# Compression ahead of the values, key weights laid out by contraction step, and the last columns in three parts

## What was changed

Four things. First, the compression's first product (`compress`) is moved from between the scores of `kw` and `ks` to right behind the queries, ahead of the query transposes and all values; its gelu on DVE and ACT is issued ahead of the `kw` softmax. Second, the weights of four of the five key tiles lie by contraction step, are split in quarters, and release two slots of the weight stream half way through the keys' second half; the fifth tile (`kb`) has its own buffers and is split later. Third, the output and down products end in three column parts (256, 128, 128) where there were two (384, 128). Fourth, behind the output product the rows of the final gain are made ahead of the square sums, and ScalarE's Silu table is warmed ahead of the squares.

```diff
 
 PLACE, FREED_BY = EARLY + list(range(12)), [0] * (len(EARLY) + 12)
 for _u in range(len(STREAM)):
-    if _u == len(Q):
+    if _u == len(Q) + 2 * len(CW1["k"]):
         PLACE += [12, 13, 14]
         FREED_BY += [0] * 3
     PLACE.append(PLACE[_u])
...
-    k.kraw = at("k_w_raw", [P, KTS, DT, P], F32, 150)
-    k.klo = at("k_w_lo", [P, KTS, DT, P], F32R, 150)
-    k.khi = at("k_w_hi", [P, KTS, DT, P], F32R, 182)
+    k.kbraw, k.kblo = at("kb_w_raw", [P, DT, P], F32, 150), at("kb_w_lo", [P, DT, P], F32R, 150)
+    k.kbhi = at("kb_w_hi", [P, DT, P], F32R, 146)
+    k.kraw, k.klo = at("k_w_raw", [P, DT, WHOLE, P], F32, 154), at("k_w_lo", [P, DT, WHOLE, P], F32R, 154)
+    k.khi = [at(f"k_w_hi{h}", [P, DT // 2, WHOLE, P], F32R, kb) for h, kb in enumerate((194, 182))]
...
-        own_cols = (slice(0, 3 * P), slice(3 * P, HALF))
+        own_cols = (slice(0, 2 * P), slice(2 * P, 3 * P), slice(3 * P, HALF))
+        OWN_PARTS = len(own_cols)
         row_halves = [slice(h * HALF // 2, (h + 1) * HALF // 2) for h in range(2)]
         LAST_BANKS = (4, 5, 6, 7, 0, 1)
-        UP_BANKS, OUT_BANKS, DN_BANKS = (3, 7), (2, 4), (0, 7)
+        UP_BANKS, OUT_BANKS, DN_BANKS = (3, 7), (2, 4, 5), (0, 7, 2)
...
+        k_quarters = [(i // 2, slice(2 * i, 2 * i + 2), slice(i % 2 * 2, i % 2 * 2 + 2)) for i in range(DT // 2)]
...
+                        sp.dma_start(k.kbraw[:, :, :], a.wkb).then_inc(s_kv_in, 16)
                         sp.dma_start(k.kraw[:, 0:2], a.wk[:, 0:2]).then_inc(s_kv_in, 16)
...
                     elif j == 8:
-                        sp.wait_ge(s_k, 2)
-                    elif j == 9:
-                        sp.wait_ge(s_k, 4)
+                        sp.wait_ge(s_k, 1)
                     elif j == 10:
-                        sp.wait_ge(s_k, KTS)
+                        sp.wait_ge(s_k, 1 + WHOLE)
+                    elif j == 11:
+                        sp.wait_ge(s_k, 1 + KTS)
                     elif j == 12:
...
+                act.wait_ge(n2.s_sqmm, 2)
+                split_hi(k, act, k.kbhi[:, :], k.kbraw[:, :], s_k_hi)
...
-                values_out(0)
-                values_out(1)
                 act.wait_ge(s_qT, 1)
                 A.activation(k.qT[:, :, :, :].rearrange("p s m i -> p m s i"),
                              bank[6][:, :].rearrange("p (m s i) -> p m s i", m=REP, s=2), ACT.Copy).then_inc(s_qT_out, 1)
-                values_out(2)
-                values_out(3)
+                act.wait_ge(s_gx, 4)
+                A.activation(k.ge[:, 2], k.ge[:, 1], ACT.Tanh, scale=math.sqrt(2 / math.pi)).then_inc(s_th, 1)
+                for tt in range(QT):
+                    values_out(tt)
...
-                act.wait_ge(s_gx, 4)
-                A.activation(k.ge[:, 2], k.ge[:, 1], ACT.Tanh, scale=math.sqrt(2 / math.pi)).then_inc(s_th, 1)
...
                 act.wait_ge(s_own_rows, 2)
                 A.activation(k.own_gate[0][:, :], bank[0][:, :], ACT.Copy).then_inc(s_own_rows_out, 1)
+                A.activation(k.warm[:, :], k.ones[:, :], ACT.Silu)
                 own_squares(0)
-                A.activation(k.warm[:, :], k.ones[:, :], ACT.Silu)
                 act.wait_ge(s_own_rstd, 1)
...
+                dve.wait_ge(s_k_hi, len(k_quarters) + 1)
+                split_lo(V, k.kblo[:, :], k.kbraw[:, :], k.kbhi[:, :], s_k_lo)
...
                     wait_product(dve, CW1["v"][-1])
+                    dve.wait_ge(s_qT, 1)
                     V.tensor_copy(x, bank[5][:, 0:HID_C]).then_inc(s_gx, 1)
...
+                gelu()
                 biased("kw")
                 factor("kw")
-                gelu()
                 biased("ks")
                 factor("ks")
...
                     for c, cols in enumerate(own_cols):
-                        wait_columns(n + 2, c, last)
+                        wait_columns((OWN_PARTS - 1) * n + c + 2, c == OWN_PARTS - 1, last)
                         if c == 0:
-                            dve.wait_ge(s_own_h, 3 * n + 1)
+                            dve.wait_ge(s_own_h, steps + 1)
                         V.tensor_tensor(k.own_t[:, cols], bank[banks[c]][:, 0:cols.stop - cols.start], k.own_gate[n][:, cols], ALU.mult)\
                             .then_inc(s_own_gated, 1)
-                        dve.wait_ge(s_own_gated, 3 * n + c + 2)
+                        dve.wait_ge(s_own_gated, steps + c + 2)
                         V.tensor_tensor(k.own_h[:, cols], k.own_t[:, cols], before[:, cols], ALU.add).then_inc(s_own_h, 1)
...
-                    products = split_terms(k.khi[:, i, kt], k.klo[:, i, kt], k.uh[:, kt, cols], k.ul[:, kt, cols])
+                    if i == WHOLE:
+                        hi, lo = k.kbhi[:, kt], k.kblo[:, kt]
+                    else:
+                        hi, lo = k.khi[kt // (DT // 2)][:, kt % (DT // 2), i], k.klo[:, kt, i]
+                    products = split_terms(hi, lo, k.uh[:, kt, cols], k.ul[:, kt, cols])
                     for j in terms:
                         w, x = products[j]
                         mm = M(bank[i if i < 2 else i + 2][:, start:start + cols.stop - cols.start], w, x,
                                start=(kt == 0 and j == 0), stop=(kt == DT - 1 and j == 2))
-                    if kt == DT - 1 and j == 2 and cols.stop == T:
+                    released = (kt == DT // 2 - 1 and i == WHOLE - 1) or kt == DT - 1
+                    if released and j == 2 and cols.stop == T:
                         mm.then_inc(s_k, 1)
-                whole = KTS - 1
-                pe.wait_ge(s_k_lo, KTS)
+                pe.wait_ge(s_k_lo, len(k_quarters))
...
-                u_own = [k.uo[:, kt] for kt in range(DT)]
-                for kt in range(DT):
-                    keys(whole, kt, slice(SWA0, T))
-                pe.wait_ge(s_uo, DT)
-                project(bank[7], Q, u_own)
-                pe.wait_ge(s_v_lo, 2)
-                token_values(0)
-                token_values(1)
-                pe.wait_ge(s_k_out, 3)
-                pe.wait_ge(s_q_out, 1)
-                for m in range(REP):
-                    mm = nc.tensor.transpose(bank[6][:, m * P:(m + 1) * P], k.q[:, m * P:(m + 1) * P], k.idF[:, :])
-                mm.then_inc(s_qT, 1)
-                token_values(2)
-                token_values(3)
-
-                pe.wait_ge(s_consts, 64)
-                for kt in range(DT):
-                    mm = both_halves(bank[4], k.uo[:, kt], k.wgn[:, kt], 3 * PAIRS, kt == 0, kt == DT - 1)
-                mm.then_inc(s_gn, 1)
-
                 def compress():
 
                     per = SLOT // HID_C
-                    pe.wait_ge(s_v_out, QT)
+                    pe.wait_ge(s_blk, 2)
                     for j in range(CMP_LEN // 2):
                         for c, x in enumerate("kv"):
                             name = CW1[x][j // per]
@@ -1544,13 +1539,36 @@
                             if j % per == per - 1:
                                 mm.then_inc(s_used, 1)
 
+                u_own = [k.uo[:, kt] for kt in range(DT)]
+                pe.wait_ge(s_k_lo, len(k_quarters) + 1)
+                for kt in range(DT):
+                    keys(WHOLE, kt, slice(SWA0, T))
+                pe.wait_ge(s_uo, DT)
+                project(bank[7], Q, u_own)
+                pe.wait_ge(s_k_out, 3)
+                compress()
+                pe.wait_ge(s_q_out, 1)
+                for m in range(REP):
+                    mm = nc.tensor.transpose(bank[6][:, m * P:(m + 1) * P], k.q[:, m * P:(m + 1) * P], k.idF[:, :])
+                mm.then_inc(s_qT, 1)
+                pe.wait_ge(s_v_lo, 2)
+                for tt in range(QT - 1):
+                    token_values(tt)
+                pe.wait_ge(s_gx, 1)
+                token_values(QT - 1)
+
+                pe.wait_ge(s_consts, 64)
+                for kt in range(DT):
+                    mm = both_halves(bank[4], k.uo[:, kt], k.wgn[:, kt], 3 * PAIRS, kt == 0, kt == DT - 1)
+                mm.then_inc(s_gn, 1)
+
                 def scores(b):
                     if b == "kw":
                         pe.wait_ge(s_qT_out, 1)
                         pe.wait_ge(s_v_out, 2)
-                        pe.wait_ge(s_blk, 2)
                     elif b == "ks":
                         pe.wait_ge(s_add, upto("kw"))
+                        pe.wait_ge(s_v_out, QT)
                     elif b == "kb":
                         pe.wait_ge(s_add, upto("ks"))
...
-                        if (b, i) == ("kw", 1):
-                            pe.wait_ge(s_gx, 1)
-                        elif (b, i) == ("kw", 2):
+                        if (b, i) == ("kw", 2):
...
                 scores("kw")
-                compress()
                 scores("ks")
                 turn("kw")
...
-                for c in range(2):
+                for c in range(OWN_PARTS):
                     one_column_part(c, bank[OUT_BANKS[c]], OUT, merged, 4, own_cols)
 
                 def own_sums(n):
-                    for h in range(2):
```

(76 more changed lines are left out.)

## The program it belongs to

```python
def nsa_compress(kraw, pos, w1, w2):
    nc = (S - CMP_LEN) // CMP_STRIDE + 1
    idx = np.arange(nc)[:, None] * CMP_STRIDE + np.arange(CMP_LEN)[None, :]
    blocks = kraw[:, idx] + pos[None, None, :, None, :]
    h = jax.nn.gelu(jnp.einsum('bnlgd,ldh->bngh', blocks, w1))
    return jnp.einsum('bngh,hd->bngd', h, w2)
...
    proj = u @ w_in
    q_n, kv_c, kv_s, kv_w, g_n, q_s, kv_b, g_m = split_cols(proj, IN_SIZES)
...
        u = modulate(h, g_mix[l], sh2, sc2)
        y = hybrid_mixer(u, w_in[l], ...)
        h = h + gt2[:, None, :] * y
        u = modulate(h, g_ffn2[l], sh3, sc3)
        h = h + FFN_RES * gt3[:, None, :] * swiglu(u, w2_gate[l], w2_up[l], w2_down[l])
    return rms_norm(h, g_final)
```

## The kernel as it stood

| | before |
|---|---|
| time, median of 3 runs | 565.09 us |
| the profiled execution: its time / the span of its slowest core | 567.0 us / 565.1 us |
| spans of the 8 cores | 558.8 to 565.1 us |
| PE busy / DVE busy / ACT busy | 550.3 us (97%) / 331.9 us (59%) / 180.4 us (32%) |
| DMA engines' mean busy share, 386.0 to 413.8 us | 0.48 |
| DMA engines' mean busy share, 440.0 to 449.8 us | 1.00 |
| PE's granted clock, 440.0 to 449.8 us | 1.00 |
| PE's granted clock, 554.0 to 565.0 us (PE busy 5.17 of 11.00 us) | 0.92 |

### Its profile

How to read it: one execution, slowest core, us unless ns; L and a number is a source line. 1 busy time by engine, 2 the same in 40 slices (tenths; PEclk the granted TensorE clock), 3 DMA queues, 4 the chain that set the end, 5 groups by cost and what they waited for, 6 DMA issues and landing times.

```text
span 565.1 us, 7065 instructions; the slowest of 8 cores (558.8 to 565.1 us)
## 1 busy us (share of the span) xinstructions
PE 550.3 (97%) x2892; PEld 416.8 (74%) x2892; DVE 331.9 (59%) x522; ACT 180.4 (32%) x281; POOL 28.3 (5%) x52
## 2 busy tenths in 40 slices
PE   7899999999999999999999999999999999999994
PEld 5788888888888888888888888889969545543332
DVE  3899894798568576656757667486460750320003
ACT  4333621223222232312213235227532775211001
POOL 0211000000000000000000000004240000000000
PEclk9799999999999999999999999999999999999999
DMA  8999959566667959467372848634479999999993
GB/s 236 333 332 316 321 179 289 208 181 256 173 224 251 294 186 290 157 187 259 97 276 76 296 165 281 224 148 148 153 221 318 331 334 341 343 340 320 340 339 143
DMA packets 27827, 139.93 MB, mean 248 GB/s; under 512 B 3345, under 2 KB 3985, under 8 KB 17810
## 3 DMA queue, kind: packets, MB, share of 16 engines
q1 hardware_dynamic: 27360, 139.21, 74.1%
q10 hardware_dynamic: 434, 0.26, 0.2%
HBM read 139.19 MB, written 0.26 MB: 247 GB/s over the span
## 4 chain that ended last, share of the span: by engine, by line
PE 80%; issue 12%; DMA 3%; DVE 2%; ACT 1%; SPq 1%; POOLq 0%; POOL 0%; DVEq 0%
PE bank L1284 35%; PE bank L1303 18%; PE bank L1361 7%; PE bank L1470 5%; PE bank L1435 5%; DMA f_raw_first<-in_gu_first 3%; PE bank L1463 3%; PE bank L1321 2%; PE bank L1485 1%; PE bank L1406 1%; PE bank L1609 1%; PE bank L1563 1%; PE bank L1592 1%; DVE minus_max L1162 0%; DVE p_window L1158 0%
## 5 line engine op out<-in xcount | busy, mean ns | idle before, releaser
L1284 PE MATMUL bank<-u_hi,f_hi_gu 128*128 128x512 f32 x288 | 112.0, 389 | 0.0
L1284 PE MATMUL bank<-u_hi,f_lo_gu 128*128 128x512 f32 x288 | 112.0, 389 | 0.0
L1284 PE MATMUL bank<-u_lo,f_hi_gu 128*128 128x512 f32 x288 | 112.0, 389 | 0.0
L969 DVE SCALAR_TENSOR_TENSOR hT<-bank,gate,hT 128x512 f32<-128x512 f32 x80 | 57.4, 747 | 20.5 <-PE bank L1303 20.5
L1284 PEld LDWEIGHTS bank<-u_hi,f_hi_gu 128*128 128x128 f32 x288 | 54.1, 188 | 11.3
L1284 PEld LDWEIGHTS bank<-u_lo,f_hi_gu 128*128 128x128 f32 x288 | 54.1, 188 | 11.2
L1284 PEld LDWEIGHTS bank<-u_hi,f_lo_gu 128*128 128x128 f32 x288 | 54.1, 188 | 11.1
L1470 PE MATMUL bank<-stream_slot,u_own 128*64 128x512 f32 (+1 forms) x288 | 61.1, 571 | 0.7 <-DMA stream_slot<-in_stream 0.3
L1303 PE MATMUL bank<-f_hid_hi,f_hi_dn 128*128 128x512 f32 x144 | 56.1, 390 | 0.1
L1303 PE MATMUL bank<-f_hid_lo,f_hi_dn 128*128 128x512 f32 x144 | 56.0, 389 | 0.0
L1303 PE MATMUL bank<-f_hid_hi,f_lo_dn 128*128 128x512 f32 x144 | 56.0, 389 | 0.0
(11 more groups left out here) (262 smaller groups left out, 784.2 us busy)
## 6 DMA issues: line engine op xcount, KB each, us to landing
stream_slot<-in_stream SPq DMA_DIRECT2D x57, 1024.0 KB, 17.2
ada_ring<-in_w_ada SPq DMA_DIRECT2D x36, 512.0 KB, 11.5
ada_extra<-in_w_ada SPq DMA_DIRECT2D x36, 512.0 KB, 12.9
f_raw_gu<-in_gu SPq DMA_DIRECT2D x18, 1024.0 KB, 8.0
f_raw_dn<-in_dn SPq DMA_DIRECT2D x18, 512.0 KB, 6.3
f_raw_first<-in_gu_first SPq DMA_DIRECT2D x8, 512.0 KB, 16.9
hT<-in_xT SPq DMA_DIRECT2D x3, 512.0 KB, 5.7
k_w_raw<-in_wk SPq DMA_DIRECT2D x1, 1536.0 KB, 10.8
```

The source lines that it names most:

```text
L969: V.scalar_tensor_tensor(k.hT[:, m], bank[4 + m % 4][:, :], k.gate[:, 0, m:m + 1], k.hT[:, m], ALU.mult, ALU.add).then_inc(s_bank, 1)
L1284: mm = M(out, w, x, start=(kt == 0 and j == 0), stop=(kt == DT - 1 and j == 2))
```

## On the chip

The edit hardly moved the run time (+0.5%).

| | before | after |
|---|---|---|
| time, median of 8 runs | 564.64 us | 567.12 us |
| the same without the two executions named below | 564.20 us | 567.11 us |
| ratio of the times, 95% interval | | 1.005 (1.0037 to 1.0063) |
| the profiled execution: its time / span of its slowest core | 567.0 / 565.1 us | 567.8 / 566.0 us |
| spans of the 8 cores | 558.8 to 565.1 us | 563.5 to 566.0 us |

The kernel became slower by 2.5 us by the medians of all executions and by 2.9 us by those of the second line, half a per cent. Note the spread of the cores in the profiled executions: it narrows from 6.3 to 2.5 us.

What follows compares the result with a forecast made beforehand. PE was taken as the bound where the change acts, hardly waiting from the keys on. Sum: 565.1 + 6.2 (exposed softmax) - 2.7 (stream) - 0.9 (tails) + 1.3 (clock) = 569.0 us, slower; range 565.0 to 573.0 us.

Steps and rivals of the forecast that it cites:

- The exposed softmax: Between keys and merge gates: 7.1 us of compression moved ahead of the values, less 0.9 us saved, costs 6.2 us.
- the saving of 0.9 us between the scores and the merge gates: Behind the kw scores: with the gelu out of the softmax chain, transposes and merge gates start about 0.9 us closer.
- The clock: Behind the new idle stretch of some 5 us: the granted clock may fall for a while; 1.3 us allowed.
- The waits for the weight stream: PE's stream waits on the slowest core: two slots loaded some 6 us earlier give back at most 2.7 us.
- The early slots: Weight stream: two slots loaded some 6 us earlier, with DMA engines half idle (share 0.48); gain at most 2.7 us.
- The finer tails and the gain's rows ahead of the sums: Two norm tails, where PE waits 2.1 us for squares: shortened by about 0.6 and 0.3 us, an estimate.

## Looking back

### Why the prediction was right, and which terms were off

The time was forecast as 569.0 us, from 565.0 to 573.0 us, slower. It became 567.12 us against 564.64 us before, ratio 1.005. The main cause is the one that was forecast: before the change, the compression's first product (7.1 us of TensorE) ran between the scores of the window branch and those of the selected branch, while VectorE and ScalarE computed the window branch's softmax. Moved ahead of the values, it covers nothing; the softmax still takes as long, and TensorE stands idle for 5.0 us. The time from the first key product to the first merge-gate product grew from 63.6 to between 70.1 and 71.0 us on every core. Moving the compression alone in the kernel before, with its gelu and its place in the stream's order, gave the same 70.1 to 70.8 us and a time of 567.67 us against 564.27 us (ratio 1.0057, interval 1.0039 to 1.0074); putting it back in the changed kernel gave 63.6 us and a time that can't be told from before (564.89 us, ratio 1.0014, interval 0.9994 to 1.0034).

Term by term:

- The exposed softmax, forecast as 7.1 us of compression less 0.9 us saved behind the scores, 6.2 us. Measured 6.5 us at full clock (70.13 - 63.61 us, with the gap filled by idle products to hold the clock up). The compression put the window branch's scores off by 6.8 us (57.16 instead of 50.34 us after the first key product). The step that was mis-sized is the saving of 0.9 us between the scores and the merge gates: it is 0.3 us only (13.27 us before from the start of the window branch's scores, 12.97 us with the gap filled). The chain from these scores to ScalarE's weighing is 8.91 us with and without the compression under it; what left the chain is the gelu's tanh ahead of ScalarE's copies, 0.3 us.
- The clock, forecast as 1.3 us. The mechanism was right: behind the idle gap the granted clock was 0.50 and the selected branch's scores took 3.78 instead of 1.99 us. The size was too large: ScalarE's chain hides most of it, and 0 to 0.9 us remained by core (mean 0.37 us, 70.50 - 70.13). Nothing remained on the three cores where the clock was full again 3.4 us behind the start of the selected branch's scores, and 0.9 us on the one where that took 5.7 us. The Trainium skill, "TensorE: Matmul & The Clock Gate", Part 1, "What's actually happening", has it that "the default state is throttled, and activity releases the throttle"; the trace agrees, with 0.50 behind the gap and 1.00 once the gap was filled.
- The waits for the weight stream, forecast as a gain of 2.7 us at most, all that TensorE waited for the stream on the slowest core. The waits are gone on every core (0.4 to 3.5 us before, mean 2.2), and the mean of the last stretch, from the second block's first product to the end, fell by 2.8 us, of which 0.15 us is the finer tail. On the slowest core it fell by 3.4 us, from 68.8 to 65.4 us, so by 0.6 us more than the 2.7 us of waits and the tail account for; where that comes from was not tried. The size was about right, the reason was wrong: the forecast gave it to the two slots of the stream that the change frees early, but with the compression moved alone, without them, no core waited for the stream either. It is given back because TensorE comes 6.5 to 7.1 us later, while the stream's last block lands only 1.5 us later. A gain of this kind is no merit of the change: it only returns part of its loss.
- The early slots and the key weights by contraction step bring nothing that can be measured. With TensorE late they have no wait to shorten. With the compression put back, the 19th of the stream's 57 blocks landed 5.3 us sooner than before, as the queue started sooner (on core 0 the DMA engines' share was 0.92 instead of 0.11 from 403 to 410 us). But then all its free slots were full (share 0.23 from 430 to 434 us), the 25th block landed 0.7 us sooner, and the last at the same time as before.
- The finer tails and the gain's rows ahead of the sums, forecast as 0.6 + 0.3 us. Measured 0.47 us behind the output product, and 0.15 us at the end (with them and the earlier Silu warm-up undone in the changed kernel, the stretch from the merge gates to the second block's first product grew from 46.0 to 46.5 us, and the one from there to the end from 65.4 to 65.5 us). They count only where TensorE does not then wait for the stream: with the compression put back, the stretch was shorter by 0.47 us again, but waits for the stream followed (3.2 us as a mean, 2.2 us before), and the time was no shorter.

As a mean of the cores this is + 6.9 (exposed softmax with the clock) - 0.5 (tail) - 2.8 (stream, with the last tail) = + 3.6 us. The spans show + 3.1 us (mean 561.3 before, 564.4 us after), as the first key product came 0.5 us sooner in that execution. The forecast's own sum was + 3.9 us. That it came so near is in part luck: the clock was put 0.9 us too high, the tails 0.3 us too high, and the exposed softmax 0.3 us too low.

The time counts the slowest core, and it rose less, by 2.5 to 2.9 us. The cores lie closer together after the move: with the compression moved alone, the mean span rose by 4.4 us (560.5 to 564.9 us, mean of the executions), the slowest core's by 3.6 us (562.6 to 566.2 us). That cores which waited longest for the stream get the most back is seen in the profiled executions; that they are the slowest ones is not. The slowest core of before in the profile (565.1 us) was slowest because its first key product came at 386.2 us, against 381.5 to 383.6 us on the others, after a granted clock of 0.51 from 20.4 to 27.3 us; its 2.7 us of waits were only the third longest.

### What to carry to other kernels

Work of a busy engine that lies in the shadow of another engine's chain is free there: before moving it forward, look for what will stand in its place, and count nearly the whole of it as a loss if nothing does (here 6.5 of 6.8 us). Waits that vanish downstream of a new delay are part of that delay, so a feature that was meant to remove them must be tried without the delay. And a queue that is started earlier only helps if the places that it fills next come free earlier too: follow the landing of its blocks to the last one. Where that one lands no sooner, what the engine saves ahead of it can come back as a wait.

### What was unexpected in the hardware

Behind the idle gap TensorE ran its selected branch's scores at half clock on every core, and they took 3.6 to 3.8 instead of 2.0 us. Three cores lost nothing by it and the others 0.1 to 0.9 us: the other engines' chain was the longer one.

Waits for the weight stream can cost more than their own length. With the compression put back, six of eight cores had a granted clock of 0.50 for a while behind such waits, and their last stretch without the waits took 67.0 to 67.6 us, against 65.6 to 65.7 us on the two others.

With the compression put back, the stream moved 270 to 327 GB/s by core from 434 to 446 us (mean 301) where the kernel before moved 318 to 334 GB/s (mean 327), both with the DMA engines' share at 0.97 to 1.01; a full share is not a full rate. What lowered the rate stays open.
